# Splitting the 512-column matmul of a split-precision linear layer into two of 256 that add in one place of PSUM

**Profile.** The page is one execution under the profiler, slowest core; times in us unless marked ns, Lnnn a source line. Parts: engine busy times, 40 slices in busy tenths (PEclk is TensorE's granted clock), DMA queues, the critical chain, the costliest instruction groups (busy, mean ns, idle before and its releaser), DMA issues.

```text
span 2993.6 us, 42805 instructions
## 1 busy us (share of the span) xinstructions
PE 2751.0 (92%) x15323; PEld 2374.1 (79%) x15323; DVE 1974.8 (66%) x2500; ACT 1206.5 (40%) x1529; POOL 22.2 (1%) x41
## 2 busy tenths in 40 slices
PE   2399898699799999999979999998979999999998
PEld 2288797557688888888868878887868888888887
DVE  6899685559888445664465978868466565655444
ACT  2144323334444334444444344454444444444343
POOL 1000000000000000000010000000000000000000
PEclk7599799789899999999989999999999999999998
DMA  9799431329488556665546545545436556665553
GB/s 325 254 367 367 142 115 55 108 69 332 154 284 268 172 189 185 188 188 187 184 130 188 183 155 164 174 155 175 162 106 188 183 184 187 184 187 183 183 192 117
DMA packets 513941, 562.40 MB, mean 188 GB/s; under 512 B 17927, under 2 KB 479171, under 8 KB 513584
## 3 DMA queue, kind: packets, MB, share of 16 engines
q1 hardware_dynamic: 512352, 558.18, 57.9%
q0 software_dynamic: 1488, 2.84, 0.5%
HBM read 558.85 MB, written 2.10 MB: 187 GB/s over the span
## 4 chain that ended last, share of the span: by engine, by line
PE 78%; DVE 10%; DMA 7%; ACT 2%; issue 2%; SPq 0%; DVEq 0%; ACTq 0%
PE ps L639 48%; PE ps L641 24%; DMA w_raw<-in_w_in 4%; DMA w_raw<-in_w_mod 2%; DVE mod_acc L1244 2%; PE ps L791 2%; DVE w_lo L1202 2%; DVE mod_acc_a L1464 1%; ACT w_hi L949 1%; DVE x_res L1347 1%; DVE rstd L1308 1%; DMA mod_w<-in_w_mod 1%; PE ps L670 1%; PE ps L741 1%; DVE ring L1334 1%
## 5 line engine op out<-in xcount | busy, mean ns | idle before, releaser
L639 PE MATMUL ps<-acts,w_hi 128*128 128x512 f32 x4976 | 1775.9, 401 | 47.5 <-DVE acts L1326 17.2
L1202 DVE TENSOR_TENSOR w_lo<-w_raw,w_hi 128x1024 fp32r<-128x1024 f32 (+1 forms) x872 | 1054.6, 1213 | 729.6 <-ACT w_hi L949 727.5
L949 ACT CAST w_hi<-w_raw 128x1024 fp32r<-128x1024 f32 (+1 forms) x872 | 906.9, 1043 | 1336.9 <-PE ps L641 1177.8
L641 PE MATMUL ps<-acts,w_lo 128*128 128x256 f32 x4976 | 1398.9, 281 | 0.0
L639 PEld LDWEIGHTS ps<-acts,w_hi 128*128 128x128 f32 x4976 | 941.1, 189 | 285.7 <-issue 47.6
L641 PEld LDWEIGHTS ps<-acts,w_lo 128*128 128x128 f32 x4976 | 945.9, 190 | 2.1 <-issue 1.7
L639 PE MATMUL ps<-ff,w_hi 128*128 128x512 f32 x1728 | 603.7, 394 | 0.0
L641 PE MATMUL ps<-ff,w_lo 128*128 128x256 f32 x1728 | 483.9, 280 | 0.0
L639 PEld LDWEIGHTS ps<-ff,w_hi 128*128 128x128 f32 x1728 | 325.5, 188 | 71.9
L641 PEld LDWEIGHTS ps<-ff,w_lo 128*128 128x128 f32 x1728 | 325.4, 188 | 0.3
L1244 DVE SCALAR_TENSOR_TENSOR mod_acc<-mod_w,silu_c,mod_acc 128x512 f32<-128x512 f32 (+1 forms) x300 | 192.9, 643 | 9.4 <-DVE mod_acc L1244 0.6
(11 more groups left out here) (227 smaller groups left out, 1385.1 us busy)
## 6 DMA issues: line engine op xcount, KB each, us to landing
w_raw<-in_w_in SPq DMA_DIRECT2D x236, 512.0 KB, 4.3
w_raw<-in_w_down SPq DMA_DIRECT2D x216, 512.0 KB, 3.4
w_raw<-in_w_gate_up SPq DMA_DIRECT2D x176, 512.0 KB, 3.5
mod_w<-in_w_mod SPq DMA_DIRECT2D x128, 512.0 KB, 8.3
w_raw<-in_w_up SPq DMA_DIRECT2D x128, 512.0 KB, 4.1
w_raw<-in_w_mod SPq DMA_DIRECT2D x64, 512.0 KB, 5.2
w_raw<-in_w_out SPq DMA_DIRECT2D x64, 512.0 KB, 4.7
w_raw<-in_w_attn_o SPq DMA_DIRECT2D x16, 512.0 KB, 3.4
```

Of the source, the lines that this page charges most:

```text
L639: pe.matmul(ps[:, bank, :], hi, lin_.act[:, kk, :, :], start=at_first, stop=False, skip_group_check=True)
L641: mm = pe.matmul(ps[:, bank, 0:T], lo, lin_.act[:, kk, 0, :], start=False, stop=at_last, skip_group_check=True)
L949: act.copy(w_hi[:, slot, 0:kn, 0:lin_.width], w_raw[:, slot, 0:kn, 0:lin_.width]).then_inc(hi_ready, 1)
L1202: dve.tensor_tensor(w_lo[cut], w_raw[cut], w_hi[cut].bitcast(F32), ALU.subtract).then_inc(lo_ready, 1)
```

**Timings so far.**

- median of 3 runs: 2988.34 us (2984.24 to 3003.58)
- profiled execution, span: 2993.6 us
- mean granted TensorE clock: 0.948
- PE busy: 2751.0 us, 92%, 15323 matmuls
- PEld busy: 2374.1 us, 79%, 15323 loads
- DVE busy: 1974.8 us, 66%
- ACT busy: 1206.5 us, 40%
- chain that ended last: PE 78%, DVE 10%, DMA 7%, ACT 2%, issue 2%
- HBM: 187 GB/s over the span

**Reference program.**

```python
proj = h @ w_in[layer]                                   # 2048 -> 6976
mix = jnp.concatenate([attn_out, rec_out], -1) @ w_out[layer]
y = jnp.square(jax.nn.relu(h @ w_up[layer])) @ w_down[layer]   # 2048 -> 8192 -> 2048
...
proj = u @ w_in[l]                                       # second block, 2048 -> 9216
merged = jax.nn.sigmoid(ga) * y_attn + jax.nn.sigmoid(gb) * y_conv
gate, up = jnp.split(u @ w_gate_up[l], 2, axis=-1)       # 2048 -> 2 x 5632
f = (jax.nn.silu(gate) * up) @ w_down[l]
```

**Patch.** Each weight tile now takes three matmuls of 256 columns, and all three add into the first half of the bank: `w_hi` with the high part, `w_hi` with the rest, `w_lo` with the high part. The second half of the bank is no longer used. `half_sum`, its copy on ScalarE and its semaphore are gone; VectorE waits for the panel's last matmul itself and copies the sum out of PSUM in place of adding two halves.

```diff
-                            pe.matmul(ps[:, bank, :], hi, lin_.act[:, kk, :, :], start=at_first,
-                                      stop=False, skip_group_check=True)
-                            mm = pe.matmul(ps[:, bank, 0:T], lo, lin_.act[:, kk, 0, :], start=False,
-                                           stop=at_last, skip_group_check=True)
+                            o = ps[:, bank, 0:T]
+                            pe.matmul(o, hi, lin_.act[:, kk, 0, :], start=at_first, stop=False,
+                                      skip_group_check=True)
+                            pe.matmul(o, hi, lin_.act[:, kk, 1, :], start=False, stop=False,
+                                      skip_group_check=True)
+                            mm = pe.matmul(o, lo, lin_.act[:, kk, 0, :], start=False, stop=at_last,
+                                           skip_group_check=True)
...
-                pair, n = bank_pair(ph, b), len(lin_.tiles)
-                if not (first and ph.panel0 + b < 2):
-                    act.wait_ge(summed, seq - 1)
-                act.copy(half_sum[:, pair, 0:n, :], ps[:, 2 * pair:2 * pair + n, T:2 * T]).then_inc(half_ready, 1)
+                pair = bank_pair(ph, b)
...
-                high, low = ps[:, 2 * pair:2 * pair + n, 0:T], half_sum[:, pair, 0:n, :]
-                dve.wait_ge(half_ready, seq + 1)
+                got = ps[:, 2 * pair:2 * pair + n, 0:T]
+                dve.wait_ge(chunk_used, chunk_seq(ph, it, chunk_ids(ph, b)[-1]) + 1)
                 if lin_.kind == "plain":
-                    dve.tensor_tensor(lin_.out[:, tiles, :], high, low, ALU.add).then_inc(summed, 1)
+                    dve.tensor_copy(lin_.out[:, tiles, :], got).then_inc(summed, 1)
                     return
                 tmp = lin_.tmp[:, pair, :, :]
-                dve.tensor_tensor(tmp, high, low, ALU.add).then_inc(summed, 1)
+                dve.tensor_copy(tmp, got).then_inc(summed, 1)
```

More of the change, by code:

```diff
@@ L186, in build @@
         acts = place("acts", [P, DT, 2, T], F32R)
-        half_sum = place("half_sum", [P, 2, 2, T], F32)
         cols = place("cols", [P, V_TILES * P], F32)
@@ L324, in build @@
         chunk_used = sem("chunk_used")
-        half_ready = sem("half_ready")
         summed = sem("summed")
```

**Outcome.** The edit cost 1.8% of the run time.

The changed kernel takes 3052.3 us (median of 4 runs, 3050.1 to 3054.5), against 2996.0 us for the kernel before (4 runs, 2984.2 to 3009.2). The ratio is 1.0185, with an interval of 1.0153 to 1.0216. It is slower; the prediction had it slightly faster. Each later ratio is against the kernel before as it ran beside that experiment (medians 3000.2 and 2994.8 us).

What follows compares the result with a forecast made beforehand. The prediction took TensorE to bound the kernel where the change acts. From 2988 us it added 8 for the weight tiles and took off 23 for the lost copy and cheaper eviction: about 2973 us, range 2940 to 3045.

Steps and rivals of the forecast that it cites:

- slightly faster: Whole kernel: 2973 us forecast; chances 0.20 for faster by over 1%, 0.54 within 1%, 0.26 slower by over 1%.
- the bound on TensorE: Where the change acts: TensorE 92% busy over the span, its two matmul lines carrying 72% of the chain of waits.
- 9 ns more per tile: Down stage: three short steps make 0.356 against 0.347 us per tile, 16 us over 1728 tiles.
- the way to the other side: Weight tiles: third load and matmul bring a fixed cost, 10 ns per tile, near 3045 us; slower by over 1%: 0.26.
- the 23 us taken off: Panel ends: time given back by the lost ScalarE copy, about 20 us, plus a few from VectorE's cheaper eviction.
- The step that failed first: Up stage: three 0.117 us steps make 0.351 us per tile, about 2 ns less, some 8 us over 4976 tiles.
- The term: TensorE's cost per weight tile, up and down stages together: about 8 us more, with an error larger than itself.
- The second step that failed: Ends of stages and short panels: some 12 ends and 16 panels, 0.6 to 0.9 us each, give back about 20 us.
- cheaper eviction: VectorE at panel ends: its eviction gets cheaper without the addition, 0.68 us each, which adds a few us of gain.
- The panels of uq and ukv: 16 short panels whose ends TensorE waits behind: 0.6 to 0.9 us given back at each.

**Why the prediction was wrong.**

**The main cause.** Splitting the 512-column matmul gives every weight tile (128 x 128 weights) a third weight load, and the loads lost the slack that they had. With the split put in alone, into the kernel before, with its two places in PSUM and its eviction, the time was 3050.6 us, as slow as the whole change (3052.3); with the new eviction alone it was 2994.9 us, a ratio of 0.9995 (0.9963 to 1.0026). A tile took 0.347 us for its 768 columns where two of the three loads were cut to half width, and 0.349 us for three full loads where the middle matmul was cut to 192 or to 128 columns. In full, with both, it takes 0.360 us in the up stage (the multiplication by `w_up`), against 0.353 before. All of these are read between 1199 and 1245 us. Cutting both kinds of work together took the tile to 0.322 us and the kernel to 2838.1 us, 214 us below the changed one, though each cut alone took 63 us or less.

**What held.** The prediction placed the bound on TensorE, saw that columns stay at 768 per tile, and took the number of tiles, 6928. For the down stage (the multiplication by `w_down`) it worked out 9 ns more per tile; 8 ns were measured where it was read (0.355 for 0.347 us), and 5 ns in an earlier down stage (285 tiles in 100 us for 289). As the way to the other side it named a cost of 10 ns per tile, near 3045 us, since short steps with a load behind each had been seen only one at a time. That reason is the one that came, with 8.2 ns per tile (56.7 us of busy time over 6928 tiles), though not as a fixed cost, since 44 of 56 us went when two loads were halved. That its time lay so near is luck in part: it still had the 23 us taken off that did not come.

**The step that failed first.** The prediction took the 256-column step (from the start of that matmul to the start of the next), behind which a load was already hidden, 0.117 us in the up stage, times three: 0.351 us, 2 ns less than before. The measured steps are 0.120 us, and the tile 0.360. That step had been seen once per tile, behind a step of 0.236 us in which a load of its own had time to spare. A lone short step can borrow from a long neighbour. The run with 192 columns in the middle shows this: its short step was 0.09 us, and the next one, with 256 columns as before, took 0.14. So the period over a whole tile counts, with the loads counted as a line of work of their own, not one step times three. The term was sized at 8 us for all tiles together (2 ns on 4976 tiles are 10 us and not 8, so its own steps give about 6); it measured 56.7 us by TensorE's busy time. Rows with two decimals also leave errors of the size in question: 2 ns on each of three steps are 42 us here. Of the 79.3 us between the forecast and the measured time, about 48.7 are this term, 23 the one that follows, and 7.6 the median of the kernel before, 2996.0 for 2988.3 us.

The Trainium skill, TensorE: Matmul & The Clock Gate, section Back-to-back issue gap, says that the spacing of matmuls is set by the load and the matmul together, pipelined; by that rule the trace agrees. The Trainium skill gives on the same page, section LDWEIGHTS (loading the stationary operand), the number of columns over 1.2 in ns, so 107 ns for 128 columns; three loads would be an estimated 0.320 us per tile by that figure and stay hidden under the 0.347 us of the columns. The floor measured here is 0.116 us per load, and the measurement decides.

**The second step that failed.** The prediction gave about 23 us to the removal of ScalarE's copy and to a cheaper eviction. The eviction alone brought nothing that can be measured: 2994.9 us, a ratio of 0.9995 whose interval, down to 0.9963, leaves room for 11 us and not for 20. VectorE had waited 48 us for that copy, but behind the copy stood the end of the panel's matmuls: by its rows VectorE now waits for TensorE directly, 43.5 us in all (15.4 for the copy into `tmp`, 9.3 and 3.8 into `q` and `kv`, 9.2 into `ym`, 3.4 into `pr`, 2.4 into `proj`). The wait changed its name and shrank by 4.4 us, not by 20, and TensorE's idle time by 1.7 us. The panels of uq and ukv gave little either: from the first to the last of the `q` evictions there were 23.1 us before and 21.6 after, and of the `kv` evictions 22.7 and 22.7.

```profile
L1273 DVE COPY q<-ps 128x512 f32<-128x512 f32 x8 | 5.5, 690 | 9.3 <-PE ps L642 9.3
...
L1273 DVE COPY kv<-ps 128x512 f32<-128x512 f32 x8 | 5.5, 689 | 3.8 <-PE ps L642 3.7
```

Nor was the eviction cheaper for VectorE: a copy of 128x512 from PSUM took 684 ns, and the addition of one operand in PSUM and one in SBUF had taken 685. The Trainium skill, VectorE: DVE Perf Modes, section Why PSUM operands drop a tier, has float32 from PSUM at the basic rate because PSUM has one read port for VectorE; by that rule too the trace agrees.

**What stays open.** Neither limit, 0.347 or 0.349 us, explains 0.360 by itself. That two lines of work that hand over at each step cost more than the longer of them is argued here, not shown. Halving a load also halved the partitions of PSUM that its matmul writes, and no run took these apart. The kernel with 128 columns in the middle matmul took 29 us longer than the one with 192. In the profiled executions 14.5 of 25.0 us of this had come by the end of the first attention, where the granted clock between 620 and 660 us was 0.50 for 0.88, which has nothing to do with the columns of a weight tile as far as the runs show. Why its down stages were slower too (284 tiles in 100 us for 289) is not known.

**What to carry to other kernels.**

Count weight loads as a second budget beside moved columns: here a full load of 128 columns cost 0.116 us and 256 float32r columns 0.116 us, so near 256 columns per load both are used up, and a split that leaves columns alone is still not free. Read the period over a whole tile, not the shortest step. Do not read a limit from the loads' busy share: it was 100% at 0.360, at 0.347 and at 0.322 us per tile. To find a limit, cut one kind of work and then both. And when a wait is to be removed, look at what the awaited instruction was itself waiting for: a copy that is gone gives back at most its own duration, and only where nothing else fills it.

**What the runs showed of the hardware that was not expected.**

- The kernel before runs its up stages, with the same code on TensorE, at different paces. Here are the first matmuls of tiles (the x), counted in 100 us of two up stages, with granted clock, DMA share and GB/s:

```profile
850.00:950.00 100.00, 100.00 (x290) 1.00 0.85 283
...
1200.00:1300.00 100.00, 100.00 (x284) 1.00 0.61 185
```

  That is 2% at a granted clock of 1.00. With the eviction alone changed, the stretch from 2300 to 2400 us held 290, where the kernel before had 284. The changed kernel had 279, 279 and 278 in these three stretches. No run shows what sets the pace.
- The granted clock in the first attention differs from execution to execution. Between 620 and 660 us it was 0.89 in the kernel before and 0.50 with the eviction alone changed, and VectorE's first write of `y` started at 674.5 and 693.7 us. That is 19.2 us, while the whole spans differ by 9.4 (2993.6 and 3003.0 us). The runs of the kernel before spread over 25 us and those of the changed one over 4; both effects are large enough for that, and no run tested it.
- A third matmul as such costs little: with two loads at half width, three matmuls ran at 0.347 us per tile in the up stage at 1240 us, where two had taken 0.353. In the down stage from 1040 to 1140 us they were slower than two, with 284 tiles for 289, and over the whole kernel the ratio was 1.0038 (1.0010 to 1.0066).
- The fastest pace read in a timeline for 768 moved columns is 0.452 ns each (0.347 us / 768) at a granted clock of 1.00, which is 1.08 cycles of 2.4 GHz.
